# A hybrid decoder layer on 8 cores: mq1's query tiles behind key 4 and head 0's scores, k1's loads ahead of mq1's, and new orders of splits and gate sums

## The chip, the cores and the metric

The kernel runs on the 8 cores of one Trainium2 chip, each core with a block of 128 of the 1024 tokens as its own. The time is that of the slowest core, in microseconds of the device, as a median over runs. Each core has TensorE (PE, with its weight loads, PEld), VectorE (DVE), ScalarE (ACT), GpSimd (POOL) and SyncE (SP), which issues nearly all DMAs here. Each engine takes its instructions strictly in the order in which they are written; semaphores order the engines among each other.

## The reference, cut to what matters

```python
mod = jax.nn.silu(c) @ w_ada[l] + b_ada[l]
shift, scale, gate = jnp.split(mod, 3, axis=-1)
h = rmsnorm(x, norm_w[l]) * (1.0 + scale[:, None, :]) + shift[:, None, :]
proj = h @ w_in[l]
aq, ak, av, az, mq, mk, mv, mo, mz, mi, mf, ga, gm = jnp.split(proj, split_idx, axis=-1)
att = sliding_window_attention(rope(aq), rope(ak), av, att_sinks[l])
y_att = (att * jax.nn.silu(az)) @ w_att_branch[l]
mq = jax.nn.silu(causal_conv(mq, conv_q[l]))
mk = jax.nn.silu(causal_conv(mk, conv_k[l])) * (M_HEAD_DIM ** -0.5)
hm = mlstm_chunkwise(mq, mk, mv, i_pre, logf)
hm = rms(hm) * m_norm_w[l] * jax.nn.sigmoid(mo)
y_m = (hm * jax.nn.silu(mz)) @ w_m_branch[l]
merged = jax.nn.sigmoid(ga) * y_att + jax.nn.sigmoid(gm) * y_m
x = x + gate[:, None, :] * (merged @ w_out[l])
return rmsnorm(x, final_norm_w)
```

The convolutions have four taps. The matrix memory has four heads; a core computes its block's scores against all blocks, weighted by decays that come from the gates mi and mf (in the kernel the "row chain").

## The kernel before, in words

**Numbers.** Products are made of float32 in two halves (`_hi`, `_lo`, type fp32r) and three passes. Each weight unit is loaded into `raw`, ACT rounds it to `w_hi` (`split_high`), and DVE writes `w_lo = raw - w_hi` over the raw unit (`split_low`). mq0 and mq1 are not split: their tiles multiply float32 `raw` by `h_own`.

**The ring.** A chunk is 512 columns of a weight matrix, in four units of 512 KB. There are eight slots, four for each parity of a chunk's place in `CHUNKS`; a load waits until TensorE has freed the slot (`slot_free`). SP's program is one list, written out by hand: modulation tiles (`load_ada`), `load_gate(n)` (a 512 KB tile for the gate's modulation, two buffers, waiting for POOL's `gate_sums(n - 2)`), weight chunks and, later, x again (`x2`).

**The head.** x is normalized and turned; the modulation columns j = 0..7 are made either on TensorE (`mod_sums`, for j in `TILED_MODS`) followed by one DVE copy (`move_rows`), or by nine DVE operations (`ada_sum`), and `mod_columns(j)` on TensorE adds them over partitions at a place in the loop over k0 that `MODS_AFTER` names.

**The middle, in TensorE's order.** Key tiles 0 to 2, the gates' products, key 3 (both halves), mq0's two pairs of query tiles (`query_tiles`), then alternately one step of the row chain (`row_o`, `row_t`, `row_m`: tiny matmuls that wait for `row_dve`) and a longer piece: mq1's first pair, mq1's second pair, key 4's first half; then `g_col` and `m_bc`, key 4's second half, `key_query(0)` (head 0's scores), key 5, `key_query(1)`, keys 6 and 7 with `key_query(2)`, kvp and kvo, `key_query(3)`, aq0, aq1, and from there the branches. Keys 4 to 7 come from chunk k1, one unit each.

**The other engines in the middle.** ACT copies each key tile out of the banks with the last tap's factor (`key_in`), later applies Silu (`key_out`); `query_in(n)` copies a pair's tiles into xq and scales the last tap into `query`. DVE adds the other three taps: `convolve_key` (reads the banks, 128x1021) and `convolve_query(n)` (two small masks and six operations of 128x128, all in SBUF). DVE also has the row chain, the low splits, `decay_scores`, `score_low`, the rotary work (`angles`, `rope`, `rope_keys`) and `x_low`. POOL has `gate_sums(n)` (five operations in SBUF) and `mask_own(h)`, which `decays(h)` on ACT needs.

```python
pool.wait_ge(bg_loaded, 16)
for n in range(5):
    gate_sums(n)
mask_own(0)
for n in range(5, KT):
    gate_sums(n)
```

**Banks.** `BANK_USES` is a hand-written list of who uses which of the eight PSUM banks in which order; a use waits until the former one is read out.

Of the kernel before, what the change touches and what calls it, by code (L numbers as in the profile page):

```python
# [7 lines left out]
F32 = mybir.dt.float32  # L8
# [7 lines left out]
P = 128  # L16
# [6 lines left out]
HD = 64  # L23
# [57 lines left out]
CHUNKS = ["k0", "mq0", "mq1", "k1", "kv", "aq0", "aq1", "az0", "az1", "mo0", "mo1", "mz0", "mz1", "ga0", "ga1",  # L81
# [7 lines left out]
HALF_OF = {name: n % 2 for n, name in enumerate(CHUNKS[:CHUNKS.index("gm1")])} | {"wo0": 2, "wo1": 3}  # L89
# [3 lines left out]
LATE_SLOT = {unit: n % SLOTS for n, unit in enumerate(LATE_UNITS)}  # L93
# [33 lines left out]
def token_use(name, q):  # L127
# [18 lines left out]
              ("gate_t", (6,)), ("rows", (7,)), ("mq00", (2, 3)), ("mq01", (4, 5)), ("row_o", (6,)), ("mq10", (2, 3)), ("row_t", (7,)),  # L146
# [20 lines left out]
def build(nc, x, weights, ada, ada_gate, vec_pack, row_pack, selectors, w_gates, positions, sinks, inv_freq, b_gate, final_w, out):  # L167
    with ExitStack() as ctx:
# [101 lines left out]
        xq = place("xq", [P, KT, HALO + P], F32, dec_at)  # L270
# [140 lines left out]
        def _(sp):  # L411
# [86 lines left out]
        def _(pe):  # L498
# [122 lines left out]
            def key_query(h):  # L621
# [3 lines left out]
                pe.wait_ge(q_ready, 1)  # L625
# [146 lines left out]
            query_tiles("mq1", (0,))  # L772
# [5 lines left out]
            query_tiles("mq1", (1,))  # L778
# [3 lines left out]

            late_key_tile(4, (0,))
# [10 lines left out]
            late_key_tile(4, (1,))  # L794
            key_query(0)
# [110 lines left out]
        def _(act):  # L906
# [113 lines left out]
            key_in(3)  # L1020

# [233 lines left out]
        def _(pool):  # L1255
# [710 lines left out]
```

## Time and profile before

| what | us |
|---|---|
| runs | 385.38, 387.2, 401.95; median 387.2 |
| the profiled execution's own time | 387.15 |
| its span, core 5 (the slowest) | 385.2 |
| spans of the other cores | 379.1 to 384.5 |
| busy in the span | PE 351.5, PEld 293.3, DVE 274.0, ACT 244.3, POOL 59.2 |

Times are counted from the span's start. An idle time in brackets is that of the engine just ahead of the row, with what ended it. A matmul row shows the time until its result is out, so rows overlap; the distance between starts is the rate. PEclk is the granted clock, 1.00 for 2.4 GHz; matmuls at 1.2 GHz count as half.

### The profile page before, as it was taken

Reading aid. Unit: us, or ns where it says so; the run is one execution under the profiler, and the core shown is the slowest. Engines: PE = TensorE matmul, PEld = TensorE weight load, DVE = VectorE, ACT = ScalarE, POOL = GpSimd, SP = SyncE. Lnnn points to the kernel's source line nnn. Section 1 sums busy time; section 2 is a strip of 40 time slices with the busy share of each in tenths; the row PEclk is TensorE's granted clock in tenths of the full one; section 3 lists DMA queues with packets and bytes.
Section 4 is the critical chain, followed back from the end, with each engine's and each line's share of the span. In section 5 each row is a group of like instructions: output and inputs, shape, how many; then the busy total and the mean of one; then the engine's idle time right before and its main releaser. Section 6 shows DMA issues by size and latency. Waiting matters only on the chain.

```text
span 385.2 us, 5085 instructions; the slowest of 8 cores (379.1 to 385.2 us)
## 1 busy us (share of the span) xinstructions
PE 351.5 (91%) x1862; PEld 293.3 (76%) x1862; DVE 274.0 (71%) x420; ACT 244.3 (63%) x363; POOL 59.2 (15%) x84
## 2 busy tenths in 40 slices
PE   0699899999789999999799879999999999999893
PEld 0587677778778888888678657878888888897682
DVE  0574969439639796489796798583768687788975
ACT  3665564543627829586873767786987785577742
POOL 3320000699301960000000000000000000010000
PEclk9969899999989999999899998999999999999999
DMA  7999972122895310556886645362376975599911
GB/s 220 318 336 339 271 275 85 56 82 83 250 301 215 109 40 16 140 167 203 269 305 225 201 144 182 134 191 90 105 269 195 309 282 196 177 333 294 353 47 54
DMA packets 28722, 75.70 MB, mean 197 GB/s; under 512 B 2965, under 2 KB 11157, under 8 KB 27674
## 3 DMA queue, kind: packets, MB, share of 16 engines
q1 hardware_dynamic: 28410, 74.85, 59.6%
q10 hardware_dynamic: 288, 0.52, 0.4%
q8 instruction: 15, 0.25, 0.3%
q14 instruction: 9, 0.07, 0.1%
HBM read 74.84 MB, written 0.52 MB: 196 GB/s over the span
## 4 chain that ended last, share of the span: by engine, by line
PE 45%; issue 23%; DVE 11%; POOL 8%; DMA 7%; ACT 6%; SPq 1%; POOLq 0%; DVEq 0%; ACTq 0%
PE pp L502 13%; PE pp L504 13%; PE pp L503 13%; DVE w_lo L405 4%; DMA x_in<-x 3%; POOL gate_tile L1300 3%; DMA raw<-weights 3%; POOL gate_tile L1296 2%; DVE x_lo L1543 2%; DVE keys L1451 2%; PE pp L629 2%; PE pp L662 2%; ACT w_hi L399 2%; ACT squares L920 1%; PE pp L652 1%
## 5 line engine op out<-in xcount | busy, mean ns | idle before, releaser
L405 DVE TENSOR_TENSOR w_lo<-raw,w_hi 128x1024 fp32r<-128x1024 f32 x84 | 99.8, 1227 | 27.0 <-ACT w_hi L399 25.3
L399 ACT ACTIVATE w_hi<-raw 128x1024 fp32r<-128x1024 f32 x84 | 83.9, 1051 | 7.2 <-DMA raw<-weights 5.9
L502 PE MATMUL pp<-ht_hi,w_hi 128*128 128x512 f32 x128 | 52.2, 408 | 0.9 <-DVE w_lo L405 0.3
L503 PE MATMUL pp<-ht_lo,w_hi 128*128 128x512 f32 x128 | 50.6, 395 | 0.0
L504 PE MATMUL pp<-ht_hi,w_lo 128*128 128x512 f32 x128 | 50.5, 394 | 0.0
L502 PE MATMUL pp<-w_hi,ho_hi 128*128 128x512 f32 x104 | 43.8, 422 | 5.8 <-DVE w_lo L405 3.8
L504 PE MATMUL pp<-w_hi,ho_lo 128*128 128x512 f32 x104 | 42.4, 408 | 0.0
L503 PE MATMUL pp<-w_lo,ho_hi 128*128 128x512 f32 x104 | 42.3, 406 | 0.0
L1451 DVE SCALAR_TENSOR_TENSOR keys<-pp,vec,keys 128x1021 f32<-128x1021 f32 (+2 forms) x24 | 30.8, 1282 | 0.9
L502 PEld LDWEIGHTS pp<-w_hi,ho_hi 128*128 128x128 f32 x104 | 20.3, 196 | 12.7 <-DVE w_lo L405 3.8
L502 PEld LDWEIGHTS pp<-ht_hi,w_hi 128*128 128x128 f32 x128 | 24.3, 190 | 7.3 <-issue 2.3
L504 PEld LDWEIGHTS pp<-ht_hi,w_lo 128*128 128x128 f32 x128 | 24.5, 191 | 5.4
L503 PEld LDWEIGHTS pp<-ht_lo,w_hi 128*128 128x128 f32 x128 | 24.4, 191 | 4.6
L502 PE MATMUL pp<-at_hi,x_hi 128*128 128x512 f32 x64 | 25.3, 395 | 0.0
L503 PE MATMUL pp<-at_lo,x_hi 128*128 128x512 f32 x64 | 24.9, 390 | 0.0
L504 PE MATMUL pp<-at_hi,x_lo 128*128 128x512 f32 x64 | 24.9, 390 | 0.0
L519 PE MATMUL pp<-vec,x_in 128*128 128x128 f32 x64 | 12.6, 384 | 13.3 <-DVE x_in L1367 13.3
L939 ACT ACTIVATE xt<-xt,shift,scale 128x512 f32<-128x512 f32 x16 | 12.9, 809 | 17.7 <-DVE scale L1380 17.7
L504 PEld LDWEIGHTS pp<-w_hi,ho_lo 128*128 128x128 f32 x104 | 20.3, 195 | 5.0
L503 PEld LDWEIGHTS pp<-w_lo,ho_hi 128*128 128x128 f32 x104 | 20.4, 196 | 4.7 <-issue 0.2
L519 PEld LDWEIGHTS pp<-vec,x_in 128*128 128x128 f32 x64 | 11.9, 209 | 13.7 <-issue 13.7
L1300 POOL TENSOR_TENSOR gate_tile<-gate_tile 128x512 f32<-128x512 f32 (+2 forms) x24 | 20.8, 866 | 1.9
(256 smaller groups left out, 699.8 us busy)
## 6 DMA issues: line engine op xcount, KB each, us to landing
raw<-weights SPq DMA_DIRECT2D x92, 512.0 KB, 5.4
ada_tile<-ada SPq DMA_DIRECT2D x8, 1024.0 KB, 13.6
x_in<-x SPq DMA_DIRECT2D x8, 512.0 KB, 11.6
gate_tile<-ada_gate SPq DMA_DIRECT2D x8, 512.0 KB, 4.1
x<-x SPq DMA_DIRECT2D x8, 512.0 KB, 6.7
aside_raw<-weights SPq DMA_DIRECT2D x8, 512.0 KB, 7.1
fin_w<-final_w SPq DMA_DIRECT2D x1, 512.0 KB, 10.0
res<-x SPq DMA_DIRECT2D x1, 512.0 KB, 11.0
```

The costliest lines, as they stand in the source:

```text
L399: act.activation(w_hi[s][:, :, :], raw[s][:, :, :], ACT.Copy).then_inc(hi_made, 1)
L405: dve.tensor_tensor(w_lo[s][:, :, :], raw[s][:, :, :], w_hi[s][:, :, :].bitcast(F32), ALU.subtract).then_inc(lo_made, 1)
L502: pe.matmul(o, lh, rh, start=first, stop=False)
L503: pe.matmul(o, lh, rl, start=False, stop=False)
L504: return pe.matmul(o, ll, rh, start=False, stop=last)
L519: ins = pe.transpose(bank(BANKS[f"xt{n}"][half])[:, j * P:(j + 1) * P], x_in[:, n, (4 * half + j) * P:(4 * half + j + 1) * P], ident)
L629: ins = pe.matmul(bank(BANKS[name][n // 4])[:, (n % 4) * P:(n % 4 + 1) * P], keys[:, h % 2, f, n * P:(n + 1) * P], query[:, 2 * h + f, :], ...
L662: ins = pe.matmul(bank(BANKS[name][0])[:, j * HD:(j + 1) * HD], prob_t[:, blk, j, :], v_tok[:, blk, i * HD:(i + 1) * HD], start=(blk == 0) ...
L939: act.activation(h, h, ACT.Identity, scale=scale[:, k:k + 1], bias=shift[:, k:k + 1]).then_inc(h_made, 1)
L1296: pool.tensor_tensor(tile[:, :, :], tile[:, :, :], silu_c[:, :, None].broadcast_to([P, KT, P]), ALU.mult).then_inc(gate_stepped, 1)
L1300: pool.tensor_tensor(tile[:, 0:rows, :], tile[:, 0:rows, :], tile[:, rows:2 * rows, :], ALU.add).then_inc(gate_stepped, 1)
L1451: dve.scalar_tensor_tensor(out=k[:, late:], in0=wide(f"key{c}")[:, 0:S - late], scalar=col(V_CK, 4 * c + j), in1=k[:, late:], op0=ALU.mult ...
```

## The change

- `CHUNKS` has k1 ahead of mq1, and the parities of the ring follow (`HALF_OF`, `LATE_SLOT`).
- TensorE does key 4's halves where mq1's pairs stood, then `key_query(0)`, and mq1's pairs behind `m_bc`. Banks are dealt out anew.
- SP issues k1 between gate tiles 3 and 4, mq1 behind gate tile 5, gate tiles 6 and 7 behind it, and kv behind aq0's first unit.
- POOL does all eight `gate_sums` ahead of `mask_own(0)`.
- xq lies in `r2` (where `at_hi` comes later) and not where the decays are, so `decays(0)` no longer waits for the query taps, and `score_high(0)` does.
- `query_out` applies Silu to two of the four pairs at a time, and `key_query(h)` needs only the half with its head.
- Modulation column 3 is summed on TensorE.
- DVE and ACT take k1's splits, `convolve_query`, `angles`, kv's, aq's and az1's splits and `x_low` in other places.

The diff, without context lines (a context line of the parameters, empty lines and the unchanged body of `angles` are left out):

```diff
@@ -58,9 +58,9 @@
-SUMS_AFTER = {(0, 0, 0): 1, (0, 1, 0): 2, (2, 1, 2): 5}
+SUMS_AFTER = {(0, 0, 0): 1, (0, 1, 0): 2, (1, 0, 2): 3, (2, 1, 2): 5}
-TILED_MODS = (0, 1, 2, 5)
+TILED_MODS = (0, 1, 2, 3, 5)
@@ -78,7 +78,7 @@
-CHUNKS = ["k0", "mq0", "mq1", "k1", "kv", "aq0", "aq1", "az0", "az1", "mo0", "mo1", "mz0", "mz1", "ga0", "ga1",
+CHUNKS = ["k0", "mq0", "k1", "mq1", "kv", "aq0", "aq1", "az0", "az1", "mo0", "mo1", "mz0", "mz1", "ga0", "ga1",
@@ -86,11 +86,11 @@
-HALF_OF = {name: n % 2 for n, name in enumerate(CHUNKS[:CHUNKS.index("gm1")])} | {"wo0": 2, "wo1": 3}
+HALF_OF = {name: (n + (n > 3)) % 2 for n, name in enumerate(CHUNKS[:CHUNKS.index("gm1")])} | {"wo0": 2, "wo1": 3}
-LATE_SLOT = {unit: n % SLOTS for n, unit in enumerate(LATE_UNITS)}
+LATE_SLOT = {unit: (n + UNITS) % SLOTS for n, unit in enumerate(LATE_UNITS)}
@@ -143,8 +143,8 @@
-              ("gate_t", (6,)), ("rows", (7,)), ("mq00", (2, 3)), ("mq01", (4, 5)), ("row_o", (6,)), ("mq10", (2, 3)), ("row_t", (7,)),
-              ("mq11", (4, 5)), ("row_m", (6,)), ("key4", (2, 3)), ("g_col", (7,)), ("m_bc", (6,)), ("s0", (4, 5)), ("key5", (0, 1)), ("s1", (6, 7)), ("key6", (4, 5)), ("key7", (2, 3)), ("s2", (6, 7)),
+              ("gate_t", (6,)), ("rows", (7,)), ("mq00", (2, 3)), ("mq01", (4, 5)), ("row_o", (6,)), ("key4", (2, 3)), ("row_t", (7,)),
+              ("row_m", (6,)), ("s0", (4, 5)), ("g_col", (7,)), ("m_bc", (6,)), ("mq10", (0, 1)), ("mq11", (6, 7)), ("key5", (0, 1)), ("s1", (6, 7)), ("key6", (4, 5)), ("key7", (2, 3)), ("s2", (6, 7)),
@@ -267,7 +267,7 @@
-        xq = place("xq", [P, KT, HALO + P], F32, dec_at)
+        xq = place("xq", [P, KT, HALO + P], F32, r2)
@@ -457,14 +457,16 @@
-            for n in range(2, 6):
+            for n in range(2, 4):
+            load("k1")
+            load_gate(4)
+            load_gate(5)
-            load("k1")
+            load_gate(7)
+            load("aq0", 0, 1)
-            load("aq0", 0, 1)
-            load_gate(7)
@@ -622,7 +624,7 @@
-                pe.wait_ge(q_ready, 1)
+                pe.wait_ge(q_ready, h // 2 + 1)
@@ -769,18 +771,17 @@
-            query_tiles("mq1", (0,))
+            late_key_tile(4, (0,))
-            query_tiles("mq1", (1,))
+            late_key_tile(4, (1,))
-            late_key_tile(4, (0,))
+            key_query(0)
@@ -791,8 +792,8 @@
-            late_key_tile(4, (1,))
-            key_query(0)
+            query_tiles("mq1", (0,))
+            query_tiles("mq1", (1,))
@@ -976,7 +977,6 @@
-                    act.wait_ge(q_conv, 3 * KT)
@@ -989,6 +989,8 @@
+                if h == 0:
+                    act.wait_ge(q_conv, 3 * KT)
@@ -1018,6 +1020,7 @@
+            split_high(act, "k1", (0,))
@@ -1026,17 +1029,20 @@
-            query_in(2)
-            split_high(act, "k1", (0,))
-            query_in(3)
-            act.wait_ge(h_lo_made, 2 * KT)
-            act.activation(ho_hi[:, :, :], ht_hi[:, :, OWN * P:].bitcast(F32), ACT.Copy).then_inc(ho_made, 1)
-            act.activation(ho_lo[:, :, :], ht_lo[:, :, OWN * P:].bitcast(F32), ACT.Copy).then_inc(ho_made, 1)
+            def query_out(half):
+                act.wait_ge(q_conv, 3 * KT // 2 * (half + 1))
+                q = query[:, 4 * half:4 * half + 4, :]
+                act.activation(q, q, ACT.Silu).then_inc(q_ready, 1)
+            query_out(0)
+            split_high(act, "k1", (2,))
+            key_out(3)
-            act.wait_ge(q_conv, 3 * KT)
-            act.activation(query[:, :, :], query[:, :, :], ACT.Silu).then_inc(q_ready, 1)
+            split_high(act, "k1", (3,))
+            key_in(4)
@@ -1047,14 +1053,17 @@
-            key_out(3)
-            split_high(act, "k1", (2, 3))
-            key_in(4)
+            query_in(2)
+            key_out(4)
+            query_in(3)
+            query_out(1)
-            key_out(4)
+            act.wait_ge(h_lo_made, 2 * KT)
+            act.activation(ho_hi[:, :, :], ht_hi[:, :, OWN * P:].bitcast(F32), ACT.Copy).then_inc(ho_made, 1)
+            act.activation(ho_lo[:, :, :], ht_lo[:, :, OWN * P:].bitcast(F32), ACT.Copy).then_inc(ho_made, 1)
@@ -1070,12 +1079,12 @@
-            split_high(act, "kv", (0,))
+            split_high(act, "kv")
+            split_high(act, "aq0", (0,))
-            split_high(act, "kv", (1, 2, 3))
+            split_high(act, "aq0", (1,))
-            split_high(act, "aq0", (0, 1))
@@ -1134,13 +1143,14 @@
+            split_high(act, "az1", (0, 1))
-            split_high(act, "az1")
+            split_high(act, "az1", (2, 3))
@@ -1283,7 +1293,6 @@
-                    pool.wait_ge(q_conv, 3 * KT)
@@ -1302,12 +1311,9 @@
-            for n in range(5):
+            for n in range(KT):
-            mask_own(0)
-            for n in range(5, KT):
-                gate_sums(n)
-            for h in range(1, MH):
+            for h in range(MH):
@@ -1405,7 +1411,7 @@
-            ada_sum(3)
+            move_rows(3)
@@ -1469,6 +1475,26 @@
+            def angles():
...
@@ -1496,6 +1522,7 @@
+            split_low(dve, "k1", (0,))
@@ -1504,6 +1531,7 @@
+            convolve_query(0)
@@ -1513,7 +1541,6 @@
-            convolve_query(0)
@@ -1523,8 +1550,8 @@
-            split_low(dve, "k1", (0,))
-            convolve_query(2)
+            convolve_key(3)
+            split_low(dve, "k1", (1,))
@@ -1534,9 +1561,8 @@
-            convolve_query(3)
-            split_low(dve, "k1", (1,))
-            convolve_key(3)
+            angles()
+            split_low(dve, "k1", (2,))
@@ -1560,45 +1586,26 @@
-            def angles():
...
-            split_low(dve, "k1", (2,))
-            angles()
+            convolve_key(4)
-            convolve_key(4)
+            convolve_query(2)
+            split_low(dve, "k1", (3,))
+            convolve_query(3)
-            split_low(dve, "k1", (3,))
-            split_low(dve, "kv", (0, 1, 2))
+            split_low(dve, "kv")
+            split_low(dve, "aq0", (0,))
-            split_low(dve, "kv", (3,))
-            split_low(dve, "aq0", (0,))
+            split_low(dve, "aq0", (1,))
+            x_low(0)
@@ -1633,21 +1640,19 @@
-            split_low(dve, "aq0", (1, 2))
+            x_low(1)
-            split_low(dve, "aq0", (3,))
+            split_low(dve, "aq0", (2, 3))
-            split_low(dve, "aq1", (0,))
-            x_low(0)
-            split_low(dve, "aq1", (1,))
+            split_low(dve, "aq1", (0, 1))
-            x_low(1)
+            x_low(2)
@@ -1710,8 +1715,10 @@
+            for n in range(3, 6):
+                x_low(n)
-            for n in range(2, NB):
+            for n in range(6, NB):
```

## Rows read from the trace of the kernel before

**Rows 1.** TensorE's waits in total: line, for whom, us, times, longest

```profile
PE pp L502 <- DVE w_lo L405: 5.2, 6, 2.4
PE pp L595 <- DMA raw<-weights: 3.1, 3, 1.4
PE pp L502 <- DVEq L1633: 2.0, 1, 2.0
```

**Rows 2.** Timeline of TensorE, core 5: start, us, operation, [idle before and releaser]

```profile
44.10 0.61 PE L546 MATMUL pp<-ones,acc 128*128 128x1 f32 x4 [1.44 <-DVE acc L1363]
...
107.15 3.67 PE L595 MATMUL pp<-h_own,raw 128*128 128x132 f32 x16 [1.12 <-DMA raw<-weights]
...
187.86 0.50 PE L502 MATMUL pp<-w_hi,ho_hi 128*128 128x512 f32 x1 [2.00 <-DVEq L1633]
...
232.01 0.50 PE L502 MATMUL pp<-w_hi,ho_hi 128*128 128x512 f32 x1 [2.40 <-DVE w_lo L405]
```

**Rows 3.** Busy time by stretch: length, PE, PEld, DVE, ACT, POOL, PEclk, DMA share, GB/s

```profile
105.00:110.00 5.00, 3.88 (x21) 3.68 (x22) 2.29 (x9) 0.12 (x1) 0.00 (x0) 0.71 1.05 323
190.00:195.00 5.00, 5.00 (x18) 3.94 (x18) 4.85 (x6) 4.71 (x6) 0.00 (x0) 0.76 0.46 118
230.00:235.00 5.00, 2.99 (x10) 2.38 (x11) 4.90 (x9) 2.79 (x10) 0.34 (x1) 0.83 0.35 107
```

**Rows 4.** Timeline of TensorE, core 5: one column's sums on TensorE

```profile
25.75 1.07 PE L534 MATMUL pp<-ada_tile,c_wide 128*32 128x256 f32 x16
```

**Rows 5.** Timeline of TensorE, core 0: modulation column 4

```profile
46.52 0.60 PE L546 MATMUL pp<-ones,acc 128*128 128x1 f32 x4 [1.20 <-DVE acc L1363]
```

**Rows 6.** Timeline of TensorE, core 5, from key 3's second half to head 0's scores

```profile
88.49 0.50 PE L502 MATMUL pp<-ht_hi,w_hi 128*128 128x512 f32 x1
...
94.06 0.38 PE L763 MATMUL pp<-vec,gate_cols 128*32 128x128 f32 x2
...
101.57 0.22 PE L771 MATMUL pp<-row_b,rows_k 32*32 32x1 f32 x2
...
110.90 3.87 PE L595 MATMUL pp<-h_own,raw 128*128 128x132 f32 x32
...
127.63 3.73 PE L629 MATMUL pp<-query,keys 128*128 128x128 f32 x32
```

**Rows 7.** The tile gate_tile, 45 to 145 us: its loads' time from issue to landing

```profile
DMA to landing us min/median/max: 3.2/4.1/11.3
```

**Rows 8.** Timeline of POOL, core 5: an operation behind DVE's, and a tile's first operation twice

```profile
128.69 1.31 POOL L1300 TENSOR_TENSOR gate_tile<-gate_tile 128x128 f32<-128x128 f32 x1
...
130.56 1.89 POOL L1296 TENSOR_TENSOR gate_tile<-gate_tile,silu_c 128x1024 f32<-128x1024 f32 x1
...
135.68 1.90 POOL L1296 TENSOR_TENSOR gate_tile<-gate_tile,silu_c 128x1024 f32<-128x1024 f32 x1
```

**Rows 9.** Timeline of DVE, core 5, in the same stretch

```profile
127.91 1.78 DVE L405 TENSOR_TENSOR w_lo<-raw,w_hi 128x1024 fp32r<-128x1024 f32 x1 [2.08 <-ACT w_hi L399]
129.62 0.41 DVE L1567 CAST pos_f<-pos_i 128x2 f32<-128x2 int32 x1
...
130.69 1.82 DVE L1573 CAST turns_i<-turns 128x64 int32<-128x64 f32 x1
...
133.91 3.74 DVE L1578 SCALAR_TENSOR_TENSOR ang<-turns,ang 128x64 f32<-128x64 f32 x4
```

**Rows 10.** Timeline of DVE, core 5: the row chain's scan, six query taps, three key taps

```profile
99.84 0.63 DVE L1505 TENSOR_TENSOR_SCAN row_b<-ones,row_l 32x128 f32<-32x128 f32 x1
...
103.26 1.92 DVE L1469 SCALAR_TENSOR_TENSOR query<-xq,vec,query 128x128 f32<-128x128 f32 x6
...
121.92 3.92 DVE L1451 SCALAR_TENSOR_TENSOR keys<-pp,vec,keys 128x1021 f32<-128x1021 f32 x3
```

**Rows 11.** Timeline of DVE, core 5: the splits of az1 and six x_low

```profile
214.26 4.63 DVE L405 TENSOR_TENSOR w_lo<-raw,w_hi 128x1024 fp32r<-128x1024 f32 x4 [5.97 <-ACT w_hi L399]
218.81 7.26 DVE L1543 SCALAR_TENSOR_TENSOR x_lo<-x,x_rstd,x_hi 128x1024 fp32r<-128x1024 f32 x6
```

More of the change, by code:

```diff
@@ L1470, in convolve_query @@
                                                  op0=ALU.mult, op1=ALU.add).then_inc(q_conv, 1)
+            def angles():
+                shape = [P, 2, HD // 2]
+                dve.wait_ge(small_loaded, 16 * 4)
+                dve.tensor_copy(pos_f[:, :], pos_i[:, :]).then_inc(angle_step, 1)
+                dve.wait_ge(angle_step, 1)
+                dve.tensor_tensor(ang[:, :, :], pos_f[:, :, None].broadcast_to(shape), freq[:, None, :].broadcast_to(shape), ALU.mult).then_inc(angle_step, 1)
+                dve.wait_ge(angle_step, 2)
+                dve.tensor_scalar(turns[:, :, :], ang[:, :, :], 1.0 / TWO_PI, None, ALU.mult).then_inc(angle_step, 1)
+                dve.wait_ge(angle_step, 3)
+                dve.tensor_copy(turns_i[:, :, :], turns[:, :, :]).then_inc(angle_step, 1)
+                dve.wait_ge(angle_step, 4)
+                dve.tensor_copy(turns[:, :, :], turns_i[:, :, :]).then_inc(angle_step, 1)
+                for n, part in enumerate((PI_A, PI_B, PI_C1, PI_C2)):
+                    dve.wait_ge(angle_step, 5 + n)
+                    dve.scalar_tensor_tensor(out=ang[:, :, :], in0=turns[:, :, :], scalar=-part, in1=ang[:, :, :],
+                                             op0=ALU.mult, op1=ALU.add).then_inc(angle_step, 1)
+                dve.wait_ge(angle_step, 9)
+                dve.tensor_scalar(ang[:, :, :], ang[:, :, :], PI_TOP, -PI_TOP, ALU.min, ALU.max).then_inc(angle_step, 1)
             convolve_key(0)
@@ L1561, in score_low @@
                 dve.tensor_tensor(at_lo[:, n, t], at_f[:, n, t], at_hi[:, n, t].bitcast(F32), ALU.subtract).then_inc(at_ready, 1)
-            def angles():
-                shape = [P, 2, HD // 2]
-                dve.wait_ge(small_loaded, 16 * 4)
-                dve.tensor_copy(pos_f[:, :], pos_i[:, :]).then_inc(angle_step, 1)
-                dve.wait_ge(angle_step, 1)
-                dve.tensor_tensor(ang[:, :, :], pos_f[:, :, None].broadcast_to(shape), freq[:, None, :].broadcast_to(shape), ALU.mult).then_inc(angle_step, 1)
-                dve.wait_ge(angle_step, 2)
-                dve.tensor_scalar(turns[:, :, :], ang[:, :, :], 1.0 / TWO_PI, None, ALU.mult).then_inc(angle_step, 1)
-                dve.wait_ge(angle_step, 3)
-                dve.tensor_copy(turns_i[:, :, :], turns[:, :, :]).then_inc(angle_step, 1)
-                dve.wait_ge(angle_step, 4)
-                dve.tensor_copy(turns[:, :, :], turns_i[:, :, :]).then_inc(angle_step, 1)
-                for n, part in enumerate((PI_A, PI_B, PI_C1, PI_C2)):
-                    dve.wait_ge(angle_step, 5 + n)
-                    dve.scalar_tensor_tensor(out=ang[:, :, :], in0=turns[:, :, :], scalar=-part, in1=ang[:, :, :],
-                                             op0=ALU.mult, op1=ALU.add).then_inc(angle_step, 1)
-                dve.wait_ge(angle_step, 9)
-                dve.tensor_scalar(ang[:, :, :], ang[:, :, :], PI_TOP, -PI_TOP, ALU.min, ALU.max).then_inc(angle_step, 1)
-            split_low(dve, "k1", (2,))
-            angles()
+            convolve_key(4)
             for half in range(2):
                 decay_scores(0, half)
-            convolve_key(4)
+            convolve_query(2)
+            split_low(dve, "k1", (3,))
+            convolve_query(3)
             for half in range(2):
                 score_low(0, half)
-            split_low(dve, "k1", (3,))
             for half in range(2):
```

## Prediction, made before the change was run

> **What bounds the kernel now.** I read the cores' spans first (379.1 to 385.2 us; the profile is of core 5, the longest), then TensorE's waits, then its timeline for where each wait stands, then DVE, ACT, POOL and SP in the same stretches. TensorE is busy for most of the span, so the question is only where it stops. Behind the head of the kernel its waits are few: 5.2 us for low halves of weights (`w_lo`, from DVE), 3.1 us for loads, 2.0 us for a bank that DVE frees late [rows 1]. They stand at 44.1 (the sums of modulation column 3, 1.44 us), before 107.2 (the loads of mq1; three waits, the last 1.12), at 187.9 (2.00, ahead of aq0) and at 232.0 (2.40, inside mo0) [rows 2]. The granted clock falls to its lower level, 1.2 instead of 2.4 GHz, a little after such a stop, and costs length times (1 - clock): 5 x 0.29 = 1.45 us in 105 to 110, 5 x 0.24 = 1.2 in 190 to 195, 5 x 0.17 = 0.85 in 230 to 235 [rows 3]. From 240 to the end TensorE runs almost without a stop. The change works on all four places, and nothing behind 240 differs but the slots of the ring.
>
> **The change part by part**, in the clock of the profile of before.
>
> *Modulation column 3.* DVE's nine operations go; TensorE gets 16 matmuls, 1.0 us at the rate of the same group for another column [rows 4], and loses the wait of 1.44 [rows 2]. But column 4 keeps its DVE sums, and they start only when column 3 is through: core 0, whose clock did not fall there, waits 1.20 again for column 4 [rows 5]. That wait stays. So the gain is 1.44 - 1.0 = 0.4, up to 1.4 if the low clock that core 5 had behind this stop also goes; lower end 0. I take **-0.5**.
>
> *mq1 behind key 4 and head 0's scores.* From the matmul of `row_o` at 101.57 to the start of mq1's second pair at 110.90 the first pair takes 9.3 us; the second, with its data there, 3.8 (3.87 shown, less the overlap) [rows 6]. Moved to behind `m_bc`, mq1's loads are long there: they are issued as mq0 is read, up to 101.6, and needed some 15 us later. So **-5.5** goes. What takes its place: key 4's first half needs k1's first unit. Its slot is k0's, free as key 3's second half runs from 88.49 to 94.06 [rows 6], so k1 lands from about 93 to 98 and is split well before 101.6. Loads cost nothing here.
>
> *The gate sums.* This is the dear part. SP now issues k1 between gate tiles 3 and 4, so tile 4 leaves at about 94.5, behind the last of k0's slots, and lands behind four loads of 512 KB. At the 323 GB/s of rows 3 (1.6 us each, an estimate) four from 90 end at 97.6 with their latency, and tile 4 at about 99.2; alone a gate tile lands in 3.2 to 4.1 [rows 7]. Before, tile 4 came without a pause behind tile 3, and tiles 5 to 7 behind `mask_own(0)`, the second of them at 130.56 [rows 8]. Now 4 to 7 run in one go: a tile takes 130.56 to 135.68, 5.1 us in five operations [rows 8], so POOL is busy from 99.2 to 119.7, just where DVE does the row chain and the taps of mq0. The rows show what that does. A DVE operation that works from SBUF alone waits until POOL's operation ends: `turns_i`, 64 wide, took 1.82 us beside POOL's 1.89, and the four steps of `ang` 3.74, one turn each [rows 8, 9]. With POOL at rest six taps of twice that width took 1.92, 0.32 each; key taps, which read PSUM, take 1.3 each, and I count them as not held [rows 10]. And when both are queued POOL goes next: the split at 127.91 held POOL's operation of 128.69 to 1.31 us, and the cast behind the split then took 0.41 for two elements [rows 8, 9].
>
> The Trainium skill says the same of this pair ("SBUF — State Buffer", Who interferes with whom): a DVE instruction with two SBUF inputs contends with a GpSimd instruction that reads SBUF, whoever issues first holds the pair for the whole instruction and the other blocks. It speaks against summing four tiles beside the taps; the trace agrees (1.82 beside 1.89). By the rule the price worked out below holds, about 381 to 385 in all; without it the first rival's 373.
>
> The price, then, at about 1.0 us a turn (5.1 / 5). The row chain (four operations, the scan last) ended at 100.5 [rows 10], 1.1 ahead of `row_o`. It now starts with POOL in its first long operation and ends at 103.7 to 104.1: TensorE waits 2.1 to 2.5. `convolve_query(0)` now stands ahead of `row_k` and `row_g`: eight operations. With a turn each it ends at 113; if the two operations of a tap share a turn (no row shows two short ones back to back against a waiting POOL), at 109.7. Then `row_o` to `row_x`, 1.5. TensorE ends key 4's first half (5.6, as 88.49 to 94.06 [rows 6]) at 109.5 and waits for `row_t` until 111.2 or 114.5: 1.9 to 4.8. The second half ends at 117 or 120; `convolve_query(1)` and `m_first` at 117 or 121.3: 0 to 1.1 for `row_m`. Head 0's scores take 3.5 (3.73 shown, less the overlap) [rows 6]. Meanwhile DVE has `convolve_key(3)` (4.3 with its mask; 3.92 shown [rows 10]), k1's second split and the five row operations, 6.9 in all, ahead of `g_col`: 3.2 to 3.5 more. Sum of the new waits 2.1 + 1.9 + 0 + 3.5 = 7.5, or 2.5 + 4.8 + 1.1 + 3.2 = 11.6; less 5.5 that is +2.0 to +6.1, and 0 to 1.5 for a low clock that no later wait hides. **Net +4.5**, bounds +2 to +7.5; I take the middle, as the one row that shows who goes next (the split's) has a longer operation than a tap.
>
> *Further orders and waits at nothing.* `score_high(0)` now waits for all query taps, since xq lies where `at_hi` begins; behind it on ACT stand `ho_hi`, the sines and `decays(1)`. TensorE needs `ho_made` only at kvp, six key halves and three heads' scores on, and head 1's scores, behind key 5's 11 us, need only the first `query_out` and `key_out(3)`. Key 5's banks wait for `query_in(2)`, behind eight decays on ACT, covered by mq1's second pair (3.8); were the decays held by `mask_own(0)`, which stands behind all gate sums, up to 2 us would show. The angles (8.0 us from the cast at 129.62 to the end of the four steps, beside POOL [rows 9]) come after POOL is done and shorten. On SP kv's loads now wait for mq1's slots, and aq0's first unit ahead of them for key 4; the split of kv comes behind key 5 and head 1's scores, 14 us after (11 and 3.5). The new parities of the ring keep each chunk two behind its slot's former user.
>
> *Stage 160 to 240.* `rope_keys(0)` no longer stands behind the split of aq0's third unit, for which ACT first had to finish `decays(3)`; so the bank is free when kvo and head 3's scores are done. That removes 2.0 and the 1.2 of low clock behind it [rows 2, 3]. For mo0: DVE idled 5.97 waiting for ACT's halves of az1, then split it (4.63) and did six `x_low` (7.26) [rows 11]; mo0's splits queued behind them. Now one of the six comes earlier, three fill the idle stretch and ACT makes half of az1 ahead of `q_t`. DVE is done some 6 us sooner, so 2.40 and 0.85 go [rows 2, 3], and of the remaining `w_lo` waits (5.2 - 2.4 = 2.8 [rows 1]) about half, 1.4. Then ACT's mo0 halves are latest, about a microsecond ahead of TensorE. Sum 2.0 + 1.2 + 2.4 + 0.85 + 1.4 = **-8**, between -2 (stops come back elsewhere: DVE is nearly full in this stage) and -9.
>
> *Sum* against the profiled execution's 387.15 (span 385.2 and 1.95 around it; the median of the runs is 387.2, so nothing is to be shifted): 387.15 - 0.5 + 4.5 - 8 = 383.15, **383.0**. The case's own range is 377 to 387.
>
> **Rivals.** First, *POOL's sums do not hold the taps up*, because tile 4 is summed beside operations that read PSUM or the taps slip in between. Against it: rows 9. For it: operations that read PSUM, the key taps among them, may take no turns. Then the waits do not appear: 387.15 - 0.5 - 5.5 - 8 = 373, clearly faster.
>
> Second, *every one of the sixteen query operations takes its own turn and each stop is followed by the low clock*. Place: TensorE's waits at `row_t` and `g_col`. For it: three of the four stops of rows 2 have such a stretch behind or beside them in rows 3. Against: a low clock inside key 4 is hidden by the next wait. Price: +7.5, two more stretches at 1.45 [rows 3], and POOL's sums drawn out by the DVE operations between (16 at 0.1 to 0.2, about 2.5), which delays `mask_own(0)` and with it mq1's banks: +13 in all, 387.15 - 0.5 + 13 - 8 = 392. It ends slower than before once this stage costs more than 8.5.
>
> Third, *the late stage gives nothing back*: the two waits return on other operations, as DVE is nearly full there (4.85 of 5 us in 190 to 195 [rows 3]). 387.15 - 0.5 + 4.5 - 2 = 389, no measurable change. For it: the work of DVE is not less. Against: the idle 5.97 that the `x_low` move into.
>
> **How the numbers follow.** Forecast 0.55, first rival 0.17, second 0.13, third 0.15. About 2% of 387.2 (7.7 us) is what a measurement of this kernel can tell from no change: faster below 379.5, slower above 394.9. The first rival and the lower quarter of the forecast's case lie below: 0.17 + 0.15 = 0.32. Above lies the upper half of the second, 0.07. Between: 0.61. Both ends of the gate sums' price, the third rival and most of the second are taken in, the best part of the first: 372 to 393.
>
> **What would show it.** Right: POOL running gate tiles 4 to 7 without a pause from about 97 to 120; query taps (128x128, DVE) at 0.6 us or more each instead of 0.32; TensorE waiting for DVE ahead of `row_o`, `row_t` and `g_col`, not for loads; no wait ahead of aq0 and less than 1 us inside mo0. Wrong: taps at 0.32 beside a busy POOL (first rival); a wait for DVE ahead of aq0, aq1 or mo0 of 2 us and more (third); the stretch from `row_o` to key 5 longer than before by over 8 us (second). The wait at modulation column 3 should be gone and one at column 4 of about 1.2 be there.

## The result and the profile after

| | before | after |
|---|---|---|
| median of 4 runs, us | 386.62 | 399.79 |
| lowest to highest | 385.38 to 401.95 | 398.96 to 400.51 |
| ratio, 95% interval | | 1.036 (1.028 to 1.044): slower |
| the profiled execution: time, span | 387.15, 385.2 | 398.96, 397.0 (core 2) |

In each of the six executions of the changed kernel on this first chip (the four of the table and two more) two to eight cores ran part of the way at a granted clock of 0.81; the same kernel took 381 us on two of the three chips on which it was run later, where most executions had nothing of it.

First the spans and mean clocks by core of the profiled execution (lines "core n: us from the first to the last instruction, clock"):

```profile
core 0: 379.1 us, clock 0.980
core 1: 376.2 us, clock 0.987
core 2: 397.0 us, clock 0.904
core 3: 396.5 us, clock 0.908
core 4: 379.3 us, clock 0.984
core 5: 377.3 us, clock 0.984
core 6: 373.4 us, clock 0.993
core 7: 376.3 us, clock 0.993
```

Six cores end at 373.4 to 379.3, where before had 379.1 to 385.2: they are some 6 us ahead. Cores 2 and 3 end 20 us behind them and set the time. Where that happens is seen in the same stretches of core 2 and of core 6 (columns as in [rows 3]; the one to read is PEclk, third from the end).

```profile
115.00:120.00 5.00, 2.12 (x16) 1.93 (x14) 4.57 (x7) 3.20 (x4) 4.69 (x5) 0.84 0.01 4
120.00:125.00 5.00, 4.82 (x22) 4.62 (x23) 4.66 (x14) 4.06 (x11) 1.20 (x2) 0.50 0.02 5
125.00:130.00 5.00, 5.00 (x42) 5.00 (x42) 4.22 (x6) 2.36 (x7) 0.33 (x1) 0.90 0.00 0
130.00:160.00 30.00, 30.00 (x139) 25.96 (x138) 17.52 (x31) 22.43 (x41) 0.60 (x2) 0.81 0.29 88
160.00:240.00 80.00, 78.98 (x348) 67.04 (x347) 57.74 (x75) 46.55 (x62) 0.83 (x2) 0.81 0.67 199
240.00:280.00 40.00, 40.00 (x188) 34.02 (x188) 21.40 (x30) 26.43 (x45) 1.48 (x3) 0.81 0.47 143
290.00:300.00 10.00, 10.00 (x53) 8.51 (x51) 4.83 (x5) 6.83 (x9) 0.00 (x0) 0.94 0.82 246
```

```profile
115.00:120.00 5.00, 2.55 (x17) 2.46 (x18) 4.75 (x8) 4.39 (x8) 4.76 (x5) 0.88 0.09 32
120.00:125.00 5.00, 5.00 (x36) 5.00 (x36) 4.72 (x11) 3.42 (x12) 2.50 (x5) 0.78 0.00 0
130.00:160.00 30.00, 30.00 (x157) 25.70 (x156) 20.11 (x33) 21.66 (x41) 0.93 (x2) 1.00 0.33 103
160.00:240.00 80.00, 77.74 (x396) 63.96 (x395) 66.05 (x87) 57.78 (x83) 1.69 (x3) 1.00 0.68 218
240.00:280.00 40.00, 40.00 (x213) 33.99 (x212) 26.86 (x36) 32.38 (x51) 1.23 (x2) 1.00 0.46 158
```

Both cores have the stop and the lower level (1.2 GHz) between 115 and 125: 0.50 in all of 120 to 125 on core 2, for a part of it on core 6, so 0.78. Core 6 then has 1.00, core 2 0.81, which is neither of the two levels. In finer stretches the fall stands at 130.0 on core 2 and 129.8 on core 3, the end at 293. TensorE is busy in all of it: 40.00 of 40 us on both cores, but 188 matmuls on one and 213 on the other. That is most of the difference between core 2 and the undisturbed cores; its size is worked out below. The profile of before has 0.81 in no steady stretch.

What answers to the rows of before, on core 6: TensorE's waits [rows 1].

```profile
PE pp L788 <- DVE row_em L1563: 3.1, 1, 3.1
PE pp L504 <- DVE w_lo L405: 2.2, 3, 1.1
PE pp L643 <- ACTq L1152: 1.1, 1, 1.1
PE pp L548 <- DVE acc L1369: 1.0, 1, 1.0
```

L788 is the transpose for `g_col`. The waits for loads (3.1) and for the bank ahead of aq0 (2.0) are gone, those for `w_lo` fell from 5.2 to 2.2, the one inside mo0 from 2.40 to 0.82; the wait at column 4 is there with 1.0. The new one is `g_col`: 3.1 here, 0.4 to 5.3 over the cores, with 0 to 3.4 more at `row_m`; together 3.1 to 6.6. There is none at `row_o` or `row_t` on any core. POOL's gate tiles 4 to 7 (the first operation of each; [rows 8]) and DVE's scan and query taps [rows 10] beside them:

```profile
100.74 1.90 POOL L1305 TENSOR_TENSOR gate_tile<-gate_tile,silu_c 128x1024 f32<-128x1024 f32 x1 [8.47 <-DMA gate_tile<-ada_gate]
...
117.12 1.94 POOL L1305 TENSOR_TENSOR gate_tile<-gate_tile,silu_c 128x1024 f32<-128x1024 f32 x1
```

```profile
97.48 0.41 DVE L1532 TENSOR_TENSOR_SCAN row_b<-ones,row_l 32x128 f32<-32x128 f32 x1
...
98.18 1.92 DVE L1475 SCALAR_TENSOR_TENSOR query<-xq,vec,query 128x128 f32<-128x128 f32 x6
...
102.82 6.49 DVE L1475 SCALAR_TENSOR_TENSOR query<-xq,vec,query 128x128 f32<-128x128 f32 x6
```

Tile 4 began at 98.5 to 100.7 over the cores, about the 99.2 of the forecast. What came out otherwise is the row chain. The prediction read its end, 100.5, from core 5, whose scan began at 99.84; on the other seven cores of before the scan began at 97.1 to 98.2, and here at 96.1 to 98.0. So the chain was through before POOL began. On core 6 so were the first six taps (0.32 us each); on cores 0, 1, 4 and 7 these took 0.59 to 0.79 each. The next six took 1.08 us each on core 6, about a turn of POOL's for each tap, and 0.94 to 1.10 over the cores. The three key taps behind them, which read PSUM, took 3.92 beside POOL on core 6, as they did in before with POOL at rest (3.92 at 175.25 on core 5).

### The profile page after: what moved, and what is told of

The parts are those of the page before. It is cut to its first block, busy times and chain, and to the rows that moved or that the text cites. A ratio compares the mean times of both kernels' runs of the same rounds, so it can differ in the third digit from the quotient of the medians.

```text
span 397.0 us, 5109 instructions; the slowest of 8 cores (373.4 to 397.0 us)
## 1 busy us (share of the span) xinstructions
PE 368.1 (93%) x1878; PEld 309.1 (78%) x1878; DVE 273.3 (69%) x412; ACT 242.5 (61%) x362; POOL 59.3 (15%) x84
## 4 chain that ended last, share of the span: by engine, by line
PE 74%; issue 9%; DVE 9%; DMA 3%; ACT 3%; SPq 1%; POOL 0%; POOLq 0%; DVEq 0%; ACTq 0%
PE pp L504 19%; PE pp L505 19%; PE pp L506 19%; DMA x_in<-x 3%; PE pp L631 3%; PE pp L597 2%; PE pp L664 2%; DVE query L1475 2%; PE pp L536 1%; DVE acc L1365 1%; PE pp L643 1%; PE pp L654 1%; DVE keys L1457 1%; PE pp L751 1%; PE pp L750 1%
## 5 line engine op out<-in xcount | busy, mean ns | idle before, releaser
L504 PE MATMUL pp<-ht_hi,w_hi 128*128 128x512 f32 x128 | 53.8, 420 | 0.4 <-DVE ht_lo L1402 0.3
L506 PE MATMUL pp<-ht_hi,w_lo 128*128 128x512 f32 x128 | 52.0, 407 | 0.0
L505 PE MATMUL pp<-ht_lo,w_hi 128*128 128x512 f32 x128 | 52.0, 406 | 0.0
L505 PE MATMUL pp<-w_lo,ho_hi 128*128 128x512 f32 x104 | 43.9, 422 | 0.0
L506 PE MATMUL pp<-at_hi,x_lo 128*128 128x512 f32 x64 | 26.3, 411 | 0.0
L505 PE MATMUL pp<-at_lo,x_hi 128*128 128x512 f32 x64 | 26.3, 411 | 0.0
L504 PEld LDWEIGHTS pp<-w_hi,ho_hi 128*128 128x128 f32 x104 | 21.8, 209 | 5.4 <-issue 1.0
L505 PEld LDWEIGHTS pp<-w_lo,ho_hi 128*128 128x128 f32 x104 | 21.8, 209 | 4.4 <-issue 0.2
L521 PE MATMUL pp<-vec,x_in 128*128 128x128 f32 x64 | 10.1, 315 | 13.0 <-DVE x_in L1373 13.0
L954 ACT ACTIVATE keys<-pp,vec 128x1024 f32<-128x1024 f32 x8 | 8.8, 1113 | 19.0 <-PE pp L506 19.0
```

The costliest lines, as they stand in the source:

```text
L504: pe.matmul(o, lh, rh, start=first, stop=False)
L505: pe.matmul(o, lh, rl, start=False, stop=False)
L506: return pe.matmul(o, ll, rh, start=False, stop=last)
L521: ins = pe.transpose(bank(BANKS[f"xt{n}"][half])[:, j * P:(j + 1) * P], x_in[:, n, (4 * half + j) * P:(4 * half + j + 1) * P], ident)
L954: act.activation(keys[:, (c // 2) % 2, c % 2, :], wide(name), ACT.Copy, scale=col(V_CK, 4 * c + HALO)).then_inc(key_tapped, 1)
```

## The experiments

Eighteen runs on five chips, here called B to F in their order. A is the chip of the first result; its number is not on record, so it may be one of the five. Kernels of one group ran on one chip beside the kernel before. A run counts as one with a pair at 0.81 by the mean clocks of its cores (0.83 to 0.92 in both of a pair).

### The stop at g_col, or the late stage? (chip B)

My first theory was that the new stop of TensorE ahead of `g_col` calls for the 0.81; the rival was the denser late stage.

gates_back, the changed kernel with

```diff
-            for n in range(KT):
+            for n in range(5):
                 gate_sums(n)
-            for h in range(MH):
+            mask_own(0)
+            for n in range(5, KT):
+                gate_sums(n)
+            for h in range(1, MH):
                 mask_own(h)
```

and gate tile 7 loaded behind kv.

> The changed kernel with POOL's order of before (gate sums 0 to 4, head 0's mask, sums 5 to 7). First theory, that TensorE's stop ahead of g_col (3 to 5 us, DVE's row chain beside POOL's sums) is what two cores answer with a granted clock of 0.81 from about 130 to 295 us: the stop at row_m and g_col falls below 1 us, no such stretch of 0.81, 378 to 382 us. Second theory, that the denser late stage (160 to 240) calls for the 0.81: the stop goes as well, the 0.81 stays, 394 to 399 us.

Measured: 389.96 us (389.54 to 390.17, 6 runs); 385.7 for before. The stop is gone on all cores, and the 0.81 is in every run, on two to six cores. The other cores end at 368 to 371. Core 0, which fell, and core 4, which did not:

```profile
110.00:119.00 9.00, 9.00 (x79) 8.76 (x79) 8.19 (x20) 7.04 (x14) 1.62 (x2) 1.00 0.18 61
119.00:120.00 1.00, 1.00 (x11) 1.00 (x10) 0.96 (x2) 1.00 (x4) 0.92 (x2) 0.94 0.00 0
120.00:160.00 40.00, 40.00 (x186) 34.68 (x185) 27.23 (x35) 24.73 (x46) 14.06 (x16) 0.81 0.40 115
...
280.00:290.00 10.00, 10.00 (x52) 8.37 (x52) 5.12 (x6) 6.58 (x8) 0.54 (x1) 1.00 0.88 261
```

```profile
120.00:160.00 40.00, 40.00 (x222) 34.76 (x222) 30.58 (x39) 27.29 (x50) 13.97 (x18) 1.00 0.49 144
```

The first theory falls: no stop, no lower level before, and 0.81 all the same, from 119.7 to 279. And core 0 was in mq1's query tiles when it fell (timeline of core 0):

```profile
114.92 7.99 PE L597 MATMUL pp<-h_own,raw 128*128 128x132 f32 x64
```

no_late, the changed kernel with the late orders of before (the splits of kv, aq0, az1 and `x_low`, on DVE and ACT):

```diff
-            x_low(1)
+            split_low(dve, "aq0", (1, 2))
             rope_keys(0, "kvo", 2)
-            split_low(dve, "aq0", (2, 3))
+            split_low(dve, "aq0", (3,))
```

> The changed kernel with the late orders of before (splits of kv, aq0 and az1, the own-block copies x_low). First theory (the stop ahead of g_col calls for the 0.81): two cores still fall to 0.81 near 130 us, and their late stage runs at 0.81 with the old waits inside it: 398 to 406 us. Second theory (the denser late stage): TensorE has its waits of 2 us ahead of aq0 and inside mo0 back, no steady 0.81, 385 to 389 us.

Measured: 390.34 us (388.77 to 400.78), ratio 1.010 (1.007 to 1.013). The waits of 2.0 and 2.4 are back; 0.81 in one run of six, on one pair of cores.

late_alone, the kernel before with the same lines of the change:

> The kernel before with the late orders alone (splits of kv, aq0 and az1, x_low). Both theories: no waits ahead of aq0 and inside mo0, about 7 us less on a core whose clock stays at 1.00. First theory: no stretch of 0.81, 378 to 381 us. Second theory: two cores fall to 0.81 once their late stage has no stops, 390 to 400 us.

Measured: 379.28 us (377.89 to 380.34), ratio 0.982 (0.978 to 0.986), no 0.81. The second theory falls as well: the dense late stage alone calls for nothing, and is worth 7 us. The order in time says the same, as the fall stood at 130 and at 119.7, and this stage begins at 160.

gates_alone, the kernel before with POOL's order of the changed kernel and gate tile 7 loaded ahead of kv:

> The kernel before with POOL's order of the changed kernel alone (all eight gate sums ahead of head 0's mask, gate tile 7 loaded ahead of kv). Both theories: the query taps run beside POOL at 0.6 us and more instead of 0.32, TensorE stops for DVE at row_t or row_m. First theory: two cores fall to 0.81 after it, 395 to 406 us. Second theory: only the stops, 386 to 393 us, no steady 0.81.

Measured: 388.89 us (386.38 to 398.82, 10 runs), ratio 1.007 (1.003 to 1.010). The second group of taps took 0.91 each on core 1, and `row_m` 3.3 of waiting; three cores show such taps (0.59 to 0.91), on the other five they stayed at 0.32. One run had a pair at 0.81.

### The row of query tiles? (chips C and D)

In gates_back four cores fell 4 to 5 us into the 64 query tiles of mq1, which now stand behind 40 other short matmuls. So the third theory was this row of short matmuls, and the fourth the query tiles by themselves.

after_again:

> The changed kernel itself once more, beside the others on the same chip, since the late orders undone left 0.81 in one run of six only. If it is the kernel that calls for the 0.81: 398 to 401 us in nearly every run. If it was the chip of the first runs: 378 to 383 us in most.

Measured: 379.97, 381.0 and, with one pair at 0.81, 394.14 us; ratio 0.984 (0.977 to 0.991). Before had a pair at 0.81 in 4 of 13 runs on this chip. So the verdict of chip A is not the kernel's alone.

gates_back_apart and apart: gates_back and the changed kernel with

```diff
             query_tiles("mq1", (0,))
+            late_key_tile(5, (0,))
             query_tiles("mq1", (1,))
-            late_key_tile(5)
+            late_key_tile(5, (1,))
```

and key 5's banks exchanged with key 7's, which made TensorE wait 2.2 to 2.5 us for key 4's banks on six cores of the first.

> POOL's order of before in the changed kernel, and mq1's two groups of 32 query tiles no longer back to back behind head 0's scores: half of key 5 between them. Third theory, that the long unbroken row of short matmuls with a weight load each (32 of head 0's scores, 8 of m_bc, 64 query tiles, 12.5 us; the 0.81 set in 4.5 us into the query tiles in all four cores) calls for the 0.81: no stretch of 0.81, 371 to 375 us. Rival, that the whole dense stream does, whatever its order: the 0.81 stays with two to six cores, 389 to 393 us.

> The changed kernel with half of key 5 between mq1's two groups of query tiles, POOL's order as changed. Third theory (the row of short matmuls calls for the 0.81): the stop ahead of g_col stays, no 0.81, 379 to 383 us. Rival (the dense stream as a whole): 0.81 from about 130 us on two cores or more, 398 to 402 us.

Measured: 394.28 (393.38 to 394.98, 6 runs) and 398.01 (395.26 to 407.47, 4 runs), 0.81 in all ten. The onsets moved: to 97.4 and 97.6 on cores 0 and 1 of the first and to 96.3 and 96.5 on cores 2 and 3 of the second, inside mq0's query tiles; to 132 on cores 2 and 3 of the first, 0.7 and 2.1 us behind mq1's second pair. The third theory falls: the long row behind the scores is not needed, as two pairs fell inside mq0's tiles and one behind a row of 32.

These runs also show how long it lasts. Wherever it began, at 96, 97, 120, 130 or 132 us, in the four profiled executions with 0.81 on chips A to C, it ended 160 to 163 us later, TensorE busy before and after. Core 0 of gates_back_apart, at both ends (97.4 and 256.9):

```profile
97.25:97.50 0.25, 0.25 (x4) 0.25 (x4) 0.24 (x1) 0.00 (x0) 0.00 (x0) 0.91 0.93 279
...
250.00:260.00 10.00, 10.00 (x52) 8.12 (x51) 7.30 (x12) 6.16 (x8) 0.61 (x1) 0.87 0.40 109
260.00:270.00 10.00, 10.00 (x57) 8.57 (x56) 4.12 (x7) 6.24 (x15) 0.61 (x1) 1.00 0.35 108
```

So the end follows the start, and not a place in the kernel's work, and each such stretch costs about the same (worked out below).

late_scores_thrice, late_alone with

```diff
+                for again in range(3 if h == 0 else 1):
                     for n in range(NB):
```

around the matmuls of a head's scores.

> The kernel before with the late orders, and head 0's score matmuls issued three times over (the same result, 64 short matmuls more, 7.6 us at full clock). Third theory: a row of 96 short matmuls calls for the 0.81 in cores that run it at full clock: 398 to 410 us. Rival: only the added work, 385 to 389 us, no steady 0.81.

Measured: 385.41 us (383.38 to 400.73, 9 runs), 0.81 in two of nine, no more than before had there (4 of 13). A row of 96 short matmuls does not do it by itself.

gates_back_mixed puts three passes of key 5 behind every four query tiles of mq1 (`mixed_tiles`, the bodies of `query_tiles` and `late_key_tile` in one loop over k).

> POOL's order of before in the changed kernel, and mq1's query tiles mixed with key 5 step by step: 4 query tiles, 3 passes of 512 columns, and so on, so that no row of query tiles stands there. Fourth theory, that a row of query tiles which both cores of a pair run at full clock calls for the 0.81 (in six pairs it set in 4 to 7 us after such a row began): no onset between 110 and 140 us any more, only onsets inside mq0's row near 97 us may be left; 371 to 374 us where none falls, 386 to 389 us with those. Rival (the whole dense stream): onsets near 119 to 135 us as before, 389 to 395 us.

late_query_thrice, late_alone with two more calls of mq1's second pair:

> The kernel before with the late orders, and mq1's second group of 32 query tiles issued three times over (the same result, 64 tiles more, 7.4 us at full clock): the same count of added short matmuls as with head 0's scores three times over, of which two runs of nine had 0.81. Fourth theory (query tiles call for it): 0.81 near 105 to 118 us in most runs, 395 to 407 us. Rival (short matmuls of any kind matter little): 0.81 in no more than a third of the runs, 385 to 388 us in the others.

after_third and late_alone_again:

> The changed kernel once more, on the chip that this call gets. If the kernel itself calls for the 0.81: in most runs, 394 to 401 us. If it is a matter of the chip: as often as the kernel before has it there, and 379 to 382 us in the other runs.

> The kernel before with the late orders alone, on another chip beside the changed kernel. Prediction's step (the late orders give back 6 to 8 us by themselves): 378 to 381 us, 0.81 in as few runs as the kernel before. If the denser late stage called for the 0.81: in more of its runs than of the kernel before.

Measured on chip D: gates_back_mixed 391.15, late_query_thrice 392.36, after_third 390.96 and late_alone_again 385.65 us, before 390.5: the late orders alone are 4.9 us ahead, the changed kernel is level. None of these is a time at full clock, as this chip gives all kernels (before too, by its mean clocks) 0.81 in another form: several stretches in each execution, most of up to 15.5 us and one of 19, more on cores 4 to 7. So the times decide little. The stretches show where it starts; starts near 95, 165, 187, 293 and 340 us are in all four kernels traced there. Core 6 of the changed kernel there:

```profile
86.00:90.00 4.00, 4.00 (x20) 3.21 (x19) 3.50 (x9) 1.06 (x1) 3.77 (x4) 1.00 0.55 169
90.00:92.00 2.00, 2.00 (x18) 1.99 (x17) 1.72 (x4) 1.88 (x2) 0.87 (x2) 0.89 1.13 383
92.00:106.00 14.00, 14.00 (x81) 12.36 (x80) 11.23 (x24) 8.32 (x14) 7.05 (x7) 0.81 0.96 296
107.00:117.00 10.00, 8.28 (x54) 7.02 (x52) 9.43 (x13) 3.71 (x6) 9.37 (x11) 1.00 0.32 105
```

90.8 is 0.7 us into mq0's tiles; the next ones start at 133 (1.9 us behind mq1's), and at 168 and 190, just behind two heads' scores. But three more start at 295, 342 and 370 among ordinary passes, and in gates_back_mixed cores 6 and 4 fell at 137.5 and 139.5 in the midst of the mixture, 14 and 18 us behind a stop of 4.7 us that the exchanged banks made. And in late_query_thrice the row of 96 query tiles started nothing: on none of the eight cores does a stretch begin between 104 and 135 us, where the row stands, though the clock was 1.00 in all of it on core 2.

```profile
107.15 11.07 PE L595 MATMUL pp<-h_own,raw 128*128 128x132 f32 x96
```

```profile
105.00:110.00 5.00, 4.89 (x43) 4.51 (x42) 1.11 (x6) 1.96 (x4) 0.00 (x0) 1.00 1.01 333
110.00:115.00 5.00, 5.00 (x47) 5.00 (x46) 3.32 (x9) 0.00 (x0) 0.00 (x0) 1.00 0.35 126
115.00:120.00 5.00, 5.00 (x38) 4.53 (x37) 1.41 (x7) 1.56 (x4) 0.00 (x0) 1.00 0.58 194
```

The 64 tiles of mq1 started nothing on cores 4 to 7 of gates_back either. So the fourth theory falls too. Rows of short matmuls are where the 0.81 often starts, but neither needed nor enough for it, and on this chip mixing them was no cure.

### The halves side by side (chips E and F)

late_and_column is late_alone with column 3's sums on TensorE:

```diff
-SUMS_AFTER = {(0, 0, 0): 1, (0, 1, 0): 2, (2, 1, 2): 5}
+SUMS_AFTER = {(0, 0, 0): 1, (0, 1, 0): 2, (1, 0, 2): 3, (2, 1, 2): 5}
-TILED_MODS = (0, 1, 2, 5)
+TILED_MODS = (0, 1, 2, 3, 5)
...
-            ada_sum(3)
+            move_rows(3)
```

column_alone is the kernel before with these lines only; the others are repeated from above.

> The changed kernel beside its two halves on one chip. If it calls for the 0.81: 394 to 401 us in most runs, more often than the kernel before. If the chip does: as often as before, 379 to 382 us in the others.

> The front of the change alone. If the front calls for the 0.81: as often as in the changed kernel, 398 to 403 us. If it takes both halves: in few runs, 388 to 391 us in the others.

> The kernel before with the late orders and column 3's sum on the tensor engine. If the front calls for the 0.81: in as few runs as the kernel before, 378 to 380 us. If the late orders do: in more runs than before, 394 us and more. Column 3 by itself is worth 0 to 1 us here.

> The changed kernel with POOL's order of before, on another chip. Cores without the 0.81 end at 368 to 372 us. If the order of work calls for the 0.81, as six runs of six on one chip say: in every run, 387 us and more. If the chip did: 371 to 374 us in most runs.

> The kernel before with column 3's sum on the tensor engine and nothing else. Prediction's step: 0.5 us less, 386 to 387 us where before has 387. Rival, from the difference between the two chips (0.982 and 0.973): 2 to 4 us less, 383 to 385 us, because the stop of 1.44 us ahead of column 3 goes and with it the low clock that follows on some cores near 45 us.

> The late orders alone, beside column 3 alone on one chip. Prediction's step: 6 to 8 us less than before, 379 to 381 us. If column 3 is worth 0.5 us, this kernel and the one with both differ by no more than that: 0.973 to 0.976 of before; if column 3 is worth 2 to 4 us, 0.980 to 0.985.

| chip | kernel | median, us | ratio to before | runs with a pair at 0.81 |
|---|---|---|---|---|
| E | before | 387.49 | | 2 of 15 |
| E | after_fourth | 381.36 | 0.984 (0.980 to 0.988) | 1 of 5 |
| E | no_late_again | 389.35 | 1.006 (1.003 to 1.008) | 1 of 11 |
| E | late_and_column | 376.67 | 0.973 (0.970 to 0.977) | 0 of 5 |
| E | gates_back_again | 390.43; one run 373.19 | | 3 of 4 |
| F | before | 386.81 | | 0 of 17 |
| F | column_alone | 385.48 | 0.997 (0.994 to 0.999) | 1 of 12 |
| F | late_alone_third | 379.16 | 0.979 (0.975 to 0.984) | 0 of 6 |

late_and_column beats both kernels. Its waits on core 0 show what is left: it keeps before's waits for mq1's loads, has no row of taps beside POOL, and the late waits are short.

```profile
PE pp L502 <- DVE w_lo L405: 3.3, 4, 1.1
PE pp L595 <- DMA raw<-weights: 3.1, 4, 0.9
PE pp L641 <- ACTq L1143: 1.1, 1, 1.1
PE pp L546 <- DVE acc L1364: 1.0, 1, 1.0
```

## Why the prediction was wrong, step by step

**The terms of the sum.** With the runs that have no 0.81, each term can be set beside a measurement of its own:

- Column 3, forecast -0.5: column_alone 386.81 x (0.9966 - 1) = -1.3 (-0.3 to -2.4). The wait at 44.1 is gone, and one of 1.0 stands at column 4, where about 1.2 was forecast.
- Late stage, forecast -8: -7.0 and -8.0 on B and F (late_alone). Its rival (nothing given back) falls.
- The front (column 3, mq1, gate sums), forecast -0.5 + 4.5 = +4.0: no_late +3.8 on B and +2.2 on E.
- In it the gate sums beside the taps, forecast +7.5 to +11.6 without the clock: on chip E the changed kernel less gates_back's one run without 0.81 is 381.4 - 373.2 = 8.2, which holds the clock too. It belongs to this order of loads and taps: the same POOL order in the kernel before (gates_alone) cost 2.6 (1.2 to 4.0). The place was partly wrong. I had waits at `row_o` (2.1 to 2.5) and `row_t` (1.9 to 4.8), as POOL was to begin ahead of the row chain, whose time I had from the one core that was late; it began behind it, and those two are 0. Waits of 3.1 to 6.6 stand at `row_m` and `g_col`, where 3.5 to 4.3 was forecast. What made up for the two is the lower level that follows: 0.88 and 0.78 on core 6 are 0.6 + 1.1 us, 0.84, 0.50 and 0.90 on core 2 are 0.8 + 2.5 + 0.5; I had 0 to 1.5 for it. In the second of mq0's groups each tap took its own turn (1.08 us), the second rival's detail. The cast `turns_i` (1.82), which the prediction set beside the rule for operations with two inputs in SBUF, has one input; the taps have two.
- mq1 moved, forecast -5.5: gates_back's run without 0.81 differs by this move, and the k1 orders that go with it, from late_and_column on the same chip: 373.2 - 376.7 = -3.5; no run moved mq1 by itself. The other way round, 373.2 - 387.5 = -14.3 less the 8.0 and 1.3 of chip F, is -5.0.

The sum of the forecast terms was -4.0; the changed kernel on chip E is 381.4 - 387.5 = -6.1. That the net of mq1 and the gate sums came so near (+4.7, as 381.4 - 376.7, against +4.5) is partly luck: about half of the forecast waits did not appear, the clock took more and the move gave less. One range was not added up rightly: the bounds of the terms give 379 to 393, not 377 to 387.

**The step that failed** is the one that the prediction put as "the change part by part, in the clock of the profile of before". It took the granted clock to be 1.00 or the lower level behind a stop. On chip A one to four pairs of cores had 0.81 in every execution, in the profiled one a pair for 163 us. What this costs per pass is seen in gates_back's core 0, first at 1.00, then at 0.81 (starts of passes of 512 columns):

```profile
108.36 0.39 PE L504 MATMUL pp<-ht_hi,w_hi 128*128 128x512 f32 x1
...
109.05 0.39 PE L504 MATMUL pp<-ht_hi,w_hi 128*128 128x512 f32 x1
```

```profile
278.04 0.43 PE L504 MATMUL pp<-w_hi,ho_hi 128*128 128x512 f32 x1
...
278.83 0.43 PE L504 MATMUL pp<-w_hi,ho_hi 128*128 128x512 f32 x1
```

Three passes take 0.69 and 0.79 us: a pass takes 1.14 times as long, and not 1 / 0.81 = 1.23 times. So 163 us hold 163 x (1 - 0.69 / 0.79) = 21 us less work, and core 2 is 20 behind the median of the undisturbed ones (397.0 - 376.8). No term and no rival held this, though one of the three runs of before on record, 401.95 us, stood 15 us above the other two, and I passed over it (its clock is not on record).

The Trainium skill has this clock ("TensorE: Matmul & The Clock Gate", Part 1: The HAM clock gate): a peak-current limit takes the whole die to 13/16 once a third core of it runs dense matmuls, for as long as the load lasts. The value agrees (0.81). The rest does not: here pairs of cores fell (2 and 3, while 0 and 1 of the same die showed no 0.81; in gates_back's profile both pairs of one die), the kernel before, with eight dense cores, had none in 53 of its 60 runs on B, C, E and F, and it ended at 293 us with TensorE as busy as before. Whether a limit of current is behind it no run here shows.

**What is shown of its cause, and what stays open.** Shown: it is neither the stop at `g_col` (gates_back has none and falls) nor the late stage (late_alone on B and F: 0 of 10 runs, and the fall comes before it). Many of its starts lie in and just behind the rows of query tiles and heads' scores. On A to C it lasted 160 to 163 us wherever it began. How often it comes depends on the order of the work: gates_back had it in 9 of 10 runs on chips B and E, before in 3 of 30 there. It also depends on the chip, or on when it was run: the changed kernel had it in six of six on A and in two of eight on C and E, before in 1 of 4 (by its time) and 6 of 28. Open: what calls for it; whether the changed kernel calls for it more often than the kernel before, since 2 of 8 and 6 of 28 do not differ, and what in gates_back's order does. That all its cores reach mq1's tiles close together (114.6 to 115.7 us after each one's own start; the changed kernel's at 118.6 to 123.2, before's second pairs at 104.3 to 110.9) is a difference that no run tests; late_and_column is as close at head 0's scores (122.9 to 124.8) and had none in five runs.

## What to carry to other kernels

Add up a change's terms for the cores that run at full clock, but look at the runs of before for a second time far above the rest: it is a price that a change may draw more often, here 20 us each time against terms of 1 to 8. Read spans and clocks by core before any wait, and take the times of a stage from several cores: the slowest one can be late there for a reason of its own, as core 5 was by some 2 us. Measure each part of a mixed change by itself: here the late orders and column 3 alone take 0.973 of the time, and mq1's move and the gate sums give 4.7 us of that back (381.4 against 376.7). Short DVE operations from SBUF that TensorE soon waits for are not put beside a long run of POOL's: here that cost 8.2 us, for four gate tiles.

## What the runs showed of the hardware

- A granted clock of 0.81, always in both cores of a pair (0 and 1, 2 and 3, and so on). In the profiled executions on chips A to C it lasted 160 to 163 us wherever it began: 119.7 to 279 (gates_back), 129.8 to 293 (the changed kernel), 97.4 to 257 and 132 to 295 (two pairs of gates_back_apart), 96.4 to 257 (apart). On chip D it lasted up to 19 us, mostly 15 on cores 4 to 7. It ended with TensorE busy.
- At 0.81 a pass of 512 columns takes 0.263 us instead of 0.230.
- Six DVE taps of 128x128 with both inputs in SBUF took 1.92 us with POOL at rest and 6.49 beside its gate sums. Three key taps of 128x1021, one of whose inputs is in PSUM, took 3.92 either way.
